# Front section rewritten around VectorE low halves and band-matrix pooling, with eleven expert-weight slots

### Which function is being tuned?

```python
hn = rmsnorm(h, g_mix); proj = hn @ w_in            # 1024 -> 2048: u | B | C | v, 512 each
for g, w in enumerate((2, 4, 8, 16)):               # pooling groups of 128 channels
    d_g = trailing_causal_mean(u_g, w) - u_g        # count is min(position, w)
y_pool = einsum('bsgc,gcd->bsgd', d, w_pool) * pool_scale
y_conv = B * causal_depthwise_conv3(C * v)
h = h + concat(y_pool, y_conv) @ w_out
hn, mn = rmsnorm(h, g_xattn), rmsnorm(mem, g_mem)   # mem: 256 tokens
q, k, v = hn @ w_q, mn @ w_k, mn @ w_v              # 4 heads of 256
h = h + (softmax(q @ k.T * 256**-0.5) @ v) @ w_o
hn = rmsnorm(h, g_moe); logits = hn @ w_router + b_router
top4 of 32; gates = softmax(top values)
gu = hn[tok] @ w_gate_up[e] + b_gate_up[e]          # 1024 -> 2048, 8 MB per expert
act = (clip(lin, -7, 7) + 1) * (min(glu, 7) * sigmoid(1.702 * min(glu, 7)))
h += gate * (act @ w_down[e] + b_down[e])           # 1024 -> 1024, 4 MB per expert
out = rmsnorm(h, g_final)
```

### What was edited?

- GpSimd no longer makes the low halves; VectorE does, with 4 low buffers instead of 2, at fixed places between its other work.
- The frames of u are projected by rows, and pooling is a matmul with a band matrix that GpSimd builds at the start.
- w_in, w_out and w_k are taken in another order; each step of w_out waits only for the tiles that it needs.
- The rows for attention are transposed without their norm; the norm goes into the scale of the scores' softmax.
- The gains of the router are multiplied into its weights, and its frames are turned in quarters.
- 11 slots of 2 MB in the on-chip memory hold expert weights, the first filled during the front; the front's ring has 8 chunks instead of 10.
- The expert loop of TensorE and of the loads is written out in full; VectorE's has 2 experts per turn instead of 4. Some expert buffers now share a place.

```diff
-FRONT_RING = 10
...
+KB = 256
+FRONT_RING = 8
...
+SLOT_ORDER = (10, 4, 2, 3, 8, 5, 0, 7, 1, 9, 6)
+RING = len(SLOT_ORDER)
+HI_BUFS, LO_BUFS = 4, 4
...
-A_USES = ["u0", "u1", "C0", "v0", "B0", "C1", "pool0", "v1", "pool1", "B1", "k0", "k1", "k2", "k3",
+A_USES = ["u0", "u1", "C0", "v0", "d0", "C1", "v1", "pool0", "d1", "B0", "pool1", "B1", "k0", "k1", "k2", "k3",
...
+        slots = [at(f"slot{i}", kb, [P, BIG]) for i, kb in enumerate((0, 16, 32, 48, 64, 80, 96, 112, 128, 176, 198))]
...
+        xg_sb = y_sb = at("xg_sb", 160, [P, HALF])
...
+        glu = act = at("glu", 167, [P, HALF])
+        lin = at("lin", 169, [P, HALF])
+        sig = actT = at("sig", 171, [P, HALF])
...
+        MIXED_FOR = (2, 2, 5, 5, 3, 3, 6, 6)
...
+                if q == FRONT_RING:
+                    sp.wait_ge(banded, GROUPS)
...
+                    sp.dma_start(slots[SLOT_ORDER[0]][:], expert_source(0, 0)).then_inc(big_full[0], 16)
...
-                before = n - RING if n >= 2 * RING + EXTRA else n - RING - EXTRA
-                sp.wait_ge(chunks_used, turn * BODY + (before + 1))
-                sp.dma_start(big[:, slot, :], expert_source(turn * UNROLL + n // PER_EXPERT, n % PER_EXPERT)) \
-                    .then_inc(big_full[slot], 16)
+                elif slot == 4:
+                    a_complete(sp, "k3")
+                elif slot == 8:
+                    a_complete(sp, "s3")
+                elif slot == 5:
+                    b, uses = t_use("P3")
+                    sp.wait_ge(t_full[b], uses)
+                elif slot == 7:
+                    a_complete(sp, "o3")
+                elif slot == 9:
+                    sp.wait_ge(halves_used, 2 * FRONT)
+                elif slot == 6:
+                    sp.wait_ge(lg_full, TC)
+                sp.dma_start(slots[slot][:], expert_source(n // PER_EXPERT, n % PER_EXPERT)).then_inc(big_full[n], 16)
+
...
+            for n in range(RING, TOTAL):
+                sp.wait_ge(chunks_used, n - RING + 1)
+                sp.dma_start(slots[SLOT_ORDER[n % RING]][:], expert_source(n // PER_EXPERT, n % PER_EXPERT)) \
+                    .then_inc(big_full[n % RING], 16)
...
-            for j in range(2 * FRONT):
-                pool.wait_ge(w_hi_ok, j + 1)
-                if j >= LO_BUFS:
-                    pool.wait_ge(halves_used, j - LO_BUFS + 1)
-                src = half_of(j // 2, j % 2)
-                shape = dict(k=src.shape[1])
-                pool.tensor_tensor(w_lo[j % LO_BUFS][:].rearrange("p (k n) -> p k n", **shape), src,
-                                   w_hi[j % HI_BUFS][:].rearrange("p (k n) -> p k n", **shape).bitcast(F32),
...
+                for part, n in ((later, P), (inside, SEQ)):
+                    step(pool.affine_select(out=part, in_=part, compare_op=ALU.is_ge, fill=0.0, base=0,
+                                            pattern=[[1, n]], channel_multiplier=-1))
+                    step(pool.affine_select(out=part, in_=part, compare_op=ALU.is_ge, fill=0.0, base=w - 1,
+                                            pattern=[[-1, n]], channel_multiplier=1))
+                step(pool.tensor_tensor(later, later, ident[:], ALU.subtract))
+                pool.tensor_tensor(inside[:, 0:P], inside[:, 0:P], ident[:], ALU.subtract).then_inc(banded, 1)
...
+            def pool_frames(i):
+
+                n = a_use(f"u{i}")
+                pe.wait_ge(a_free[n % 2], n // 2 + 1)
+                pe.wait_ge(banded, 2 * (i + 1))
+                bank = a_begin(f"d{i}")
+                for g in range(2):
+                    cols = slice(g * P, (g + 1) * P)
+                    pe.matmul(bank[:, g * SEQ:(g + 1) * SEQ], u_rows[:, i, 0, cols], band[:, 2 * i + g, 0:SEQ],
+                              start=True, stop=False, skip_group_check=True)
+                    mm = pe.matmul(bank[:, g * SEQ + P:(g + 1) * SEQ], u_rows[:, i, 1, cols], band[:, 2 * i + g, SEQ:SEQ + P],
+                                   start=False, stop=True, skip_group_check=True)
+                mm.then_inc(a_full, 1)
+
...
+            project_u(0)
+            project_u(1)
...
+            project_columns("C0", hn_hi, hn_lo)
+            project_columns("v0", hn_hi, hn_lo)
+            pool_frames(0)
+            project_columns("C1", hn_hi, hn_lo)
+            project_columns("v1", hn_hi, hn_lo)
+            pool_product(0)
+            pool_frames(1)
+            project_columns("B0", hn_hi, hn_lo)
+            pool_product(1)
+            project_columns("B1", hn_hi, hn_lo)
+
             for k in range(KC):
+                pe.wait_ge(mixed, MIXED_FOR[k])
                 project_rows("w_out", k, mix_hi, mix_lo, bank_free=row_free)
+
+            bank = a_begin("k0")
+            column_half(bank, 2 * chunk_of["k0"], mn_hi, mn_lo)
+            pe.wait_ge(h_added, 2)
+            transpose_rows("h", h_rows, 0), transpose_rows("h", h_rows, 1)
+            column_half(bank, 2 * chunk_of["k0"] + 1, mn_hi, mn_lo)
+            pe.wait_ge(h_added, 4)
+            transpose_rows("h", h_rows, 2), transpose_rows("h", h_rows, 3)
             project_columns("k1", mn_hi, mn_lo)
             project_columns("k2", mn_hi, mn_lo)
-
-            pe.wait_ge(scaled, 2)
-            transpose_rows("h", n_rows, 0), transpose_rows("h", n_rows, 1)
...
-            def experts(turn=None):
-                e0 = 0 if turn is None else turn * UNROLL
-                for u in range(UNROLL):
-                    def ring_chunk(c, u=u):
-                        return expert_chunk(pe, u * PER_EXPERT + c, turn)
-                    s = e0 + u
-                    gate_up(s, u % 2, ring_chunk)
-                    gather(s + 1)
-                    turn_gates(s, u % 2)
-                    bias_down(u % 2)
-                    turn_act(s)
-                    turn_tokens(s + 1)
-                    down(s, ring_chunk)
-                    scatter(s)
-            experts()
...
-                                           bias=smax[:, 1, h, t:t + 1], scale=HEAD_DIM ** -0.5,
+                                           bias=smax[:, 1, h, t:t + 1], scale=qscale[:, 0, t:t + 1],
...
+            def lo(*halves):
+
+                for j in halves:
+                    dve.wait_ge(w_hi_ok, j + 1)
+                    if j >= LO_BUFS:
+                        dve.wait_ge(halves_used, j - LO_BUFS + 1)
+                    src = half_of(j // 2, j % 2)
+                    shape = dict(k=src.shape[1])
+                    dve.tensor_tensor(w_lo[j % LO_BUFS][:].rearrange("p (k n) -> p k n", **shape), src,
+                                      w_hi[j % HI_BUFS][:].rearrange("p (k n) -> p k n", **shape).bitcast(F32),
+                                      ALU.subtract).then_inc(w_lo_ok, 1)
...
-                src, span, buf = u_pad[:, g, :], 1, 0
-                while span < w:
-                    lo = 2 * span - 1
-                    linked(dve.tensor_tensor(win[buf][:, lo:], src[:, lo:], src[:, lo - span:PAD + SEQ - span], ALU.add))
-                    src, span, buf = win[buf], 2 * span, 1 - buf
...
+            def gate_conv(i):
                 bank, done = a_complete(dve, f"B{i}")
-                for a in range(2):
-                    def tap(k):
-                        r = ROW_CONV + GROUPS * k + 2 * i + a
-                        return vec[:, r:r + 1]
...
-            conv_in(0), conv_out(0)
-            pool_out(0), conv_in(1), pool_out(1), conv_out(1)
-            keys_out(0)
+            lo(12, 13, 14, 15)
+            b, n = t_use("scale")
+            dve.wait_ge(t_full[b], n)
+            dve.tensor_copy(mem_scale[:], ps[:, bank_t[b], 0:SEQ]).then_inc(t_free[b], 1)
+            dve.wait_ge(t_free[b], n)
+            lo(16, 17, 18, 19)
+            conv_in(0)
+            lo(20, 21, 22, 23)
+            conv_in(1)
+            dve.wait_ge(bias_split, 2 * PARTS - 1)
+            pool_out(0)
+            lo(24, 25)
+            gate_conv(0)
+            pool_out(1)
+            lo(26, 27)
+            gate_conv(1)
...
             add_rows("w_out")
-            dve.wait_ge(h_added, 4)
+            lo(35, 36)
+            lo_tiles("h", 0, hn_hi, hn_lo, ROW_XATTN), lo_tiles("h", 1, hn_hi, hn_lo, ROW_XATTN)
+            lo(37)
+            lo_tiles("h", 2, hn_hi, hn_lo, ROW_XATTN), lo_tiles("h", 3, hn_hi, hn_lo, ROW_XATTN)
+            keys_out(0)
+            lo(38, 39)
+            keys_out(1)
             find_rstd(3)
-            normalise(3, 2)
-            keys_out(1)
-            lo_tiles("h", 0, hn_hi, hn_lo, ROW_XATTN), lo_tiles("h", 1, hn_hi, hn_lo, ROW_XATTN)
+            linked(dve.tensor_scalar(qscale[:, 1, :], stat[:, 2, 2, :], -HEAD_DIM ** -0.5, None, ALU.mult))
+            dve.tensor_scalar(qscale[:, 0, :], stat[:, 2, 2, :], HEAD_DIM ** -0.5, None, ALU.mult).then_inc(qscale_ok, 1)
...
+            lo(44, 45, 46, 47)
+            largest(0), lo(48, 49)
+            scale_probs(0), largest(1), lo(50)
+            turned(0), lo(51), scale_probs(1)
...
```

(189 more changed lines are left out.)

336 lines of the change are left out of this document (149 added, 187 removed).

### What did one profiled run look like?

One profiled execution on the slowest core, in us unless ns is written; L12 is line 12 of the kernel. 1 busy time (PEld: TensorE's weight loads), 2 busy tenths in 40 slices (PEclk: granted clock), 3 DMA queues, 4 the chain that ended last, 5 costly groups with the idle time before them and its releaser, 6 DMA issues.

```text
span 1156.5 us, 13359 instructions
## 1 busy us (share of the span) xinstructions
PE 1074.1 (93%) x5409; PEld 486.8 (42%) x5410; DVE 320.9 (28%) x539; ACT 194.3 (17%) x318; POOL 146.9 (13%) x87
## 2 busy tenths in 40 slices
PE   8988999999999999999999999999999999999995
PEld 6987898733333333333333333333333333333332
DVE  4674323422222222222222222222222222222223
ACT  6522444400000000000000000000000000000002
POOL 6765866200000000000000000000000000000000
PEclk8988999999999999999999999999999999999999
DMA  9943444899999999999999999999999999999994
GB/s 324 368 147 122 146 160 184 347 376 384 417 430 427 427 426 430 428 428 428 430 428 428 428 429 430 428 428 430 428 428 428 430 429 427 429 429 428 427 427 166
DMA packets 50268, 437.51 MB, mean 378 GB/s; under 512 B 4032, under 2 KB 21248, under 8 KB 25664
## 3 DMA queue, kind: packets, MB, share of 16 engines
q1 hardware_dynamic: 49952, 436.32, 90.7%
q0 software_dynamic: 288, 0.80, 0.3%
HBM read 435.47 MB, written 1.05 MB: 377 GB/s over the span
## 4 chain that ended last, share of the span: by engine, by line
PE 67%; DMA 15%; DVE 12%; ACT 4%; issue 1%; SPq 0%; DVEq 0%; ACTq 0%
PE ps L708 31%; PE ps L740 17%; DMA big<-in_w_gate_up 14%; PE ps L499 5%; PE ps L751 5%; PE ps L526 5%; PE ps L724 2%; DVE lin L1250 2%; DVE act L1253 2%; DVE glu L1246 2%; DVE lin L1247 1%; DVE win L1065 1%; ACT actT L801 1%; ACT y_sb L801 1%; PE ps L697 1%
## 5 line engine op out<-in xcount | busy, mean ns | idle before, releaser
L708 PE MATMUL ps<-big,xT 128*64 128x512 f32 x2032 | 443.9, 593 | 8.3 <-DMA big<-in_w_gate_up 8.3
L708 PEld LDWEIGHTS ps<-big,xT 128*64 128x64 f32 x2032 | 141.7, 137 | 292.4 <-issue 265.9
L740 PE MATMUL ps<-big,actT 128*64 128x512 f32 x1024 | 226.8, 595 | 8.0 <-ACT actT L801 8.0
L1259 DVE TENSOR_TENSOR h_rows<-ps,h_rows 128x1024 f32<-128x1024 f32 x64 | 75.4, 1220 | 271.4 <-PE ps L751 271.4
L447 POOL TENSOR_TENSOR w_lo<-ring,w_hi 128x1024 fp32r<-128x1024 f32 x56 | 135.4, 2420 | 64.6 <-PE ps L499 30.8
L740 PEld LDWEIGHTS ps<-big,actT 128*64 128x64 f32 x1024 | 70.7, 137 | 143.5 <-issue 127.6
L1246 DVE TENSOR_SCALAR glu<-ps 128x512 f32<-128x512 f32 x32 | 22.1, 692 | 385.4 <-PE ps L708 385.4
L948 ACT ACTIVATE sig<-glu 128x512 f32<-128x512 f32 x32 | 20.1, 630 | 557.2 <-DVE glu L1246 557.2
L751 PE MATMUL ps<-y_sb,g_sb 64*128 64x512 f32 x256 | 63.6, 615 | 22.3 <-ACT y_sb L801 22.3
L801 ACT ACTIVATE w_hi<-ring 128x1024 fp32r<-128x1024 f32 x56 | 59.0, 1058 | 83.9 <-PE ps L499 45.8
L682 PE MATMUL ps<-n_rows,sel 128*64 128x512 f32 x264 | 62.2, 592 | 0.0
(11 more groups left out here) (180 smaller groups left out, 729.0 us busy)
## 6 DMA issues: line engine op xcount, KB each, us to landing
big<-in_w_gate_up SPq DMA_DIRECT2D x127, 2048.0 KB, 24.2
big<-in_w_down SPq DMA_DIRECT2D x64, 2048.0 KB, 26.9
ring<-in_w_in SPq DMA_DIRECT2D x8, 1024.0 KB, 12.5
ring<-in_w_v SPq DMA_DIRECT2D x4, 1024.0 KB, 12.8
ring<-in_w_k SPq DMA_DIRECT2D x4, 1024.0 KB, 5.1
ring<-in_w_out SPq DMA_DIRECT2D x4, 1024.0 KB, 10.9
ring<-in_w_q SPq DMA_DIRECT2D x4, 1024.0 KB, 5.0
ring<-in_w_o SPq DMA_DIRECT2D x4, 1024.0 KB, 4.9
```

The costliest lines, as they stand in the source:

```text
L708: mm = pe.matmul(ps[CAP * half:CAP * (half + 1), bank, :], lhsT, w[:, a * CHUNK + bank * D + half * HALF:a * CHUNK + bank * D + (half + 1) ...
L740: mm = pe.matmul(ps[CAP * half:CAP * (half + 1), bank_y, :], lhsT, w[:, r * D + half * HALF:r * D + (half + 1) * HALF], start=False, stop= ...
L1259: dve.tensor_tensor(h_rows[:, t, :].rearrange("p (a n) -> p a n", a=2), ps[:, b:b + 2, :], h_rows[:, t, :].rearrange("p (a n) -> p a n", a ...
```

### What were the times without the change?

| | before |
|---|---|
| time, median of 3 | 1158.27 us (1157.77 to 1162.49) |
| the profiled execution's own time | 1158.33 us |
| its span | 1156.5 us |
| PE busy | 1074.1 us (93%) |
| DVE busy | 320.9 us (28%) |
| ACT busy | 194.3 us (17%) |
| POOL busy | 146.9 us (13%) |
| HBM read | 435.47 MB, 377 GB/s over the span |
| granted TensorE clock, mean | 0.988 |

### What was expected?

TensorE paces the experts with the weight stream close behind; the stream costs about 10.5 us, the front the other 230. Sum: 1158.3 - 22 (front) - 7 (stream) = 1129 us, range 1116 to 1145.

### Faster or slower?

Faster: a run takes 1.2% less time than it did.

| | before | after |
|---|---|---|
| time, median | 1158.02 us (4 runs) | 1144.74 us (1144.32 to 1145.39, 4 runs) |
| ratio, 95% interval | | 0.9878 [0.9852, 0.9904] |
| the profiled execution's own time, its span | 1158.33, 1156.5 us | 1144.32, 1142.2 us |
| POOL busy | 146.9 us | 23.5 us |
| DVE busy | 320.9 us | 343.9 us |

The account below looks back on a forecast made before the run.

Parts of the forecast that it names:

- Two limits close together: Expert phase: TensorE paces at 28.35 us per expert, weights take 29.4 us; the stream costs about 10.5 us.
- More slots take most of the stream's cost away: Expert weight loads: eleven slots instead of nine let more weights land before the experts start; 7 us of 10.5 gained.
- The front refills TensorE's holes, first expert 22 us earlier: Front, 60 to 150 us: 14 us of holes and about 7 us of low clock refilled; first expert near 208 us.
- some 60 us of low halves: VectorE in the front: low halves take about half of GpSimd's 2.42 us each, fitting beside its other work.
- the start: Start of the kernel, ahead of the front's projections: gains about 3 us.
- GpSimd quiet, VectorE quicker: VectorE in the front: its work is less slow once GpSimd is quiet; no separate size given.
- The way to the other side: Front: VectorE, in order behind waits, delivers low halves late; TensorE starves, front 20 us later, about 1168 us; slower 0.07.

### Why was the prediction wrong?

**The outcome.** The kernel became 13.3 us faster (1158.0 to 1144.7 us), less than half of the 29 us forecast, and just inside the stated range (1116 to 1145 us). The main cause is the ring that holds expert weights: it repeats 11 slots of 2 MB, where the old one repeated 8 and used a ninth once. With the ring cut to 8 slots and all else of the change kept, the time was 1158.8 us (ratio to before 1.0004 [0.9986, 1.0021]); with 9 slots it was 1155.0 us. The last two slots alone are worth 10.2 us, and the new front with nine slots 3.1 us. In the traces the last gate-up chunk of the last expert begins 14.5 us earlier than before: 10.5 us of it are the waits for weights, which are gone, and 3.9 us are the earlier first expert. That the run with 8 slots takes just the old time is in part chance, as its faster front (4.1 us) seems to make up for the once-used ninth place that it lacks; no run separates the two.

**Two limits close together: right.** The prediction said that TensorE takes 28.35 us per expert, the stream 29.4 us, and that the stream costs about 10.5 us in the end. After, the last expert starts at 1104.71 us, which is 225.91 + 31 x 28.35: the 10.5 us are gone, all of them. The pace of an expert did not change.

**More slots take most of the stream's cost away: right in kind, too small.** I took 7 us for it, and the traces give 10.5 us (the last two slots alone 10.2 us). I held some back because the loads wait in order for the attention to free slots. That order did not matter: with 11 slots the transfers moved only 4 GB/s from 226 to 230 us, so the ring is full when the experts start, and its lead is set by its depth. I had counted nine slots before, and that was nearly right: the ninth was filled only once, yet the last gate-up chunk was 10.5 us late with the old ring. One chunk is 4.9 us of stream (2.1 MB at 428 GB/s). With the new front it came 14.5 us late with 8 slots, 9.0 us with 9 (5.5 us for one slot) and not late at all with 11.

**The front refills TensorE's holes, first expert 22 us earlier: wrong, and this is the step that failed.** The first expert started 3.9 us earlier, at 225.9 us and not near 208. The old holes were read rightly (14 us from 60 to 150 us), but they were replaced more than refilled: TensorE's idle time up to the first expert was 20.8 us before and 18.7 us after. Some of the forecast came: w_in started 2.3 us earlier (38.54 to 36.27 us), w_out followed w_in with no gap, and it ended 8.1 us earlier (130.41 to 122.30 us), where the old one had begun at a lower granted clock. Not all of these 8.1 us are gain, as the first 48 matmuls of w_k (5.8 us) moved from ahead of w_out to behind it; from the end of w_out to the first expert the kernel takes 103.6 us, against 99.4 us.

What I did not follow is VectorE's new program in its order. I compared only the sum of its work, some 60 us of low halves, with the time at hand. The sum was about right (69.3 us, 1245 ns each) and did not bind. The order did: both conv products and the first gated tiles stood behind a low half, and this low half waits for a high half that ScalarE can make only when TensorE has ended the projection. So these emptyings of a bank came up to 1.06 + 1.23 us late, and the first pooled tiles stood behind six tap sums of the convolution, 2.4 us of VectorE. TensorE stood idle 9.2 us between 60 and 100 us, and from 80 to 100 us its granted clock was 0.83. With the same instructions, but each emptying put ahead of that low half and of the tap sums, the idle time fell to 0.8 us, the clock stayed at 1.00, the first expert started at 215.15 us and the kernel took 1133.4 us, 11.3 us less. How much of it belongs to the low halves and how much to the tap sums is not divided by a run. I had named VectorE's order as the way to a slower kernel, but as low halves that come late for TensorE; what the traces show is the reverse, emptyings that come late because low halves and tap sums stand ahead of them.

What the clock cost there stands in the rows: after TensorE had been idle from 75.6 to 82.5 us but for eight small matmuls (1.5 us), eight matmuls at 84.03 us took 1.91 us where the same eight take 1.12 us elsewhere in the stage. The granted clock of these two microseconds was 0.50, and 1.00 again at 88 us (stretch, length, busy us and instructions of PE, PEld, DVE, ACT and POOL, granted clock, DMA share, GB/s):

```profile
84.00:86.00 2.00, 2.00 (x12) 2.00 (x11) 0.00 (x0) 0.00 (x0) 0.00 (x0) 0.50 0.03 8
```

The Trainium skill (TensorE: Matmul & The Clock Gate, Part 1) has TensorE run at 1.2 or 2.4 GHz by its recent activity; the granted 0.50 (1.2 GHz) after the holes, and 1.00 (2.4 GHz) without them, agree with it.

**What is left of the 22 us.** With that order mended, 14.7 us of the 22 are there. From the first scores to the first chunk of w_o the kernel after takes 27.8 us (158.66 to 186.47), the one before 24.6 us (165.95 to 190.51). In the chain of the kernel after, ScalarE's high half and VectorE's low half stand there again between two pieces of TensorE:

```profile
166.35 1.06 ACT w_hi L819
167.44 1.22 DVE w_lo L1088
170.29 5.77 PE ps L476 x48
176.08 1.06 ACT w_hi L819
177.17 1.22 DVE w_lo L1088
180.02 1.74 PE ps L622 x8
```

It looks like the same pattern, here ahead of the scaling of the probabilities; no run changed it alone, so its 3.2 us are argued, not shown. Of the rest, 1.7 us are the start: with the order mended w_in began 1.3 us earlier than before (at 37.24 us), not 3. The last 2.4 us are not traced to a cause.

**GpSimd quiet, VectorE quicker: right.** The norm of the frames ahead of w_in (128x1024) took 2835 ns before and takes 750 ns after. A conv tap sum of 256 columns took 737 ns in the mean before and takes 482 ns after, but the mean of before hides that one of eight took 2.52 us and the others about 0.50.

**The way to the other side** (front 20 us longer, 1168 us) did not come; with the first expert chunk loaded only behind the front the kernel took 1148.3 us, with an interval that overlaps (0.9910 [0.9876, 0.9944] against 0.9878 [0.9852, 0.9904]), so up to 3.6 us for the early load stay open.

### What carries over to other kernels?

When a stream is slightly slower than its consumer, the end is set by the lead at the start of the stage: find out how many slots there are and how many repeat, whether the ring is full when the stage begins (the transfers pause), and price a slot by its transfer time. When work moves to an engine that also empties the matmul banks, do not compare sums: for each emptying that TensorE waits for, look at what stands directly ahead of it in that engine's order, whether this itself waits for TensorE, and whether anybody awaits it so soon. A step that needs the end of a projection belongs behind the emptying that needs the same end.

### What did the hardware show that was not expected?

VectorE's norm of the rows, 128x1024 f32 with one tensor input, took 2835 ns at 22.6 us while GpSimd was making low halves, and 750 ns in the kernel after at 21.4 us, where GpSimd is idle from 19.5 to 34.9 us: a factor of 3.8, where I had looked for a mild slowing. Before, GpSimd's low halves ran from 22.46 to 24.87 us and from 25.18 to 27.68 us; VectorE's two norm instructions started 0.1 and 0.3 us behind them and ended 0.6 us after each. The Trainium skill (SBUF — State Buffer, Terms) says that VectorE and GpSimd share one pair of ports, taken as a lock for a whole instruction, so that the loser is blocked and does not share bandwidth. The traces agree: each slow norm instruction started inside one of GpSimd's of about 2420 ns and ended only after it. No run here moved the low halves alone, so the traces do not show how much of the front's time this was worth.
